# Entry of a hybrid encoder's last stage: where its first normed tokens land, and the order of its loads

### Which function is being tuned?

```python
h = rms_norm(x, norm_g)
proj = h @ w_in                       # u | g_pool | q | k | v | g_na, 1024 columns each
pool_out = pool_mixer(u, w_pool, pool_scale) * silu(g_pool)
na_out = neighborhood_attention(q, k, v, rpb, meta_bias) * silu(g_na)
x = x + concatenate([pool_out, na_out]) @ w_out
y = rms_norm(x, final_g)              # meta tokens dropped
```

### What does the change do?

`HT3_0` changes places with `Wo2`: it now lies over the first value buffer `V0` of stage 2, whose last reader is the last unit of attention tile 12 (the last tile but one), and its load waits for that unit. `Wo2` takes the place of the stage 2 token buffer, so its load waits for the last `z` product and is issued at the start of stage 3, behind `Wg6`, `Wg7` and `Wo0`. The loads of the pool gate weights (`Wg0` to `Wg3`) are issued in tile 12 and no longer in tile 13. `HT3_0` and the windows of chunk 0 are issued one unit earlier in the last tile, ahead of `Wg4`, `Wg5`, `Wo1` and `Wo3`.

```diff
-        if t == NTL - 1 and fc == 1:
-            weights3((0, 1, 2, 3, 4, 5, 9, 10, 11), work, sg)
+        if t == NTL - 2 and fc == 1:
+            weights3((0, 1, 2, 3), work, sg)
+        if t == NTL - 1 and fc == 0:
             chunk_loads(sg, work, 0, 'pool')
+            weights3((4, 5, 9, 11), work, sg)
         if t == NTL - 1 and fc == 3:
             attention_loads(sg, work, 0)
...
-    weights3((6, 7, 8), work, sg)
+    weights3((6, 7, 8, 10), work, sg)
...
-        third += [('fgb', [128, D], F32, 60416), ('Wo2', [128, 4, 1024], BF16, 65536), ('Wo3', [128, 4, 1024], BF16, 73728)]
+        third += [('fgb', [128, D], F32, 60416), ('HT3_0', H1, BF16, 65536), ('Wo3', [128, 4, 1024], BF16, 73728)]
...
-        third += [('AB0', H1, BF16, 174016), ('HT3_0', H1, BF16, 182208)]
+        third += [('AB0', H1, BF16, 174016), ('Wo2', [128, 4, 1024], BF16, 182208)]
...
-            elif cb in (10, 11):
+            elif cb == 11:
                 q.wait_ge(*at['pv', 8 * 12 + 7, 1])
             else:
                 q.wait_ge(*at[z_end])
...
         def load_hidden(q, ci):
-            q.wait_ge(*at['z', 6, 7] if ci == 0 else at[z_end])
+            q.wait_ge(*at['pv', 8 * 12 + 7, 1] if ci == 0 else at[z_end])
```

### Where does the old version spend its time?

The page is one execution under the profiler, slowest core; times in us unless marked ns, Lnnn a source line. Parts: engine busy times, 40 slices in busy tenths (PEclk is TensorE's granted clock), DMA queues, the critical chain, the costliest instruction groups (busy, mean ns, idle before and its releaser), DMA issues.

```text
span 1731.9 us, 39553 instructions; the slowest of 8 cores (1698.9 to 1731.9 us)
## 1 busy us (share of the span) xinstructions
PE 1657.2 (96%) x14632; PEld 853.7 (49%) x14632; DVE 962.3 (56%) x1997; ACT 733.6 (42%) x1259; POOL 149.7 (9%) x250
## 2 busy tenths in 40 slices
PE   7999999999999988988999969999999999999998
PEld 3445454444455544555555634444444444444443
DVE  5344454443466655665676635655665566556654
ACT  4355543321466744655666732332333333332332
POOL 0021121112000000000122230000000000000000
PEclk9999999999999999999999989999999999999999
DMA  9799466665267585666543695552445244534421
GB/s 275 248 238 297 172 223 198 199 195 182 85 182 194 150 229 146 187 188 174 160 150 131 173 312 137 164 171 80 128 151 172 91 127 140 177 108 106 140 98 61
DMA packets 171987, 291.84 MB, mean 169 GB/s; under 512 B 72451, under 2 KB 102659, under 8 KB 163223
## 3 DMA queue, kind: packets, MB, share of 16 engines
q1 hardware_dynamic: 121367, 166.76, 32.3%
q0 software_dynamic: 37904, 95.48, 18.8%
q10 hardware_dynamic: 12528, 27.08, 4.8%
HBM read 197.70 MB, written 100.70 MB: 172 GB/s over the span
## 4 chain that ended last, share of the span: by engine, by line
PE 84%; DMA 7%; SPq 4%; ACT 2%; issue 2%; DVE 1%; POOL 0%; ACTq 0%; DVEq 0%; POOLq 0%
PE bankquad L1085 10%; PE bankpair L1111 10%; PE bankquad L1111 10%; PE bankpair L1085 9%; PE bankpair L1011 9%; PE bankpair L993 9%; PE bankquad L967 6%; PE bankpair L1068 4%; PE bankquad L956 4%; PE bankpair L956 3%; PE bankpair L967 2%; PE bankquad L1044 2%; DMA sb_STG<-tf 2%; PE bankpair L1066 2%; SPq L1559 2%
## 5 line engine op out<-in xcount | busy, mean ns | idle before, releaser
L1260 DVE TENSOR_TENSOR sb_PT<-sb_PT,sb_TF 128x768 bf16<-128x768 bf16 x320 | 155.5, 521 | 97.9 <-ACT sb_PT L1138 94.5
L1138 ACT ACTIVATE sb_PT<-bankquad 128x768 bf16<-128x768 f32 (+1 forms) x336 | 197.3, 669 | 13.6 <-ACT sb_Us L1146 10.7
L1011 PE MATMUL bankpair<-sb_Wz,sb_HT 128*128 128x512 bf16 x768 | 186.5, 387 | 15.0 <-ACT sb_Us L1146 6.0
L993 PE MATMUL bankpair<-sb_HT,sb_Wq 128*128 128x512 bf16 x768 | 185.0, 386 | 5.1 <-ACT sb_PT L1138 4.1
L1085 PE MATMUL bankpair<-sb_HT,sb_Wg 128*128 128x512 bf16 x768 | 179.2, 382 | 9.9 <-DMA sb_HT<-hT_s 9.9
L1085 PE MATMUL bankquad<-sb_HT,sb_Wg 128*128 128x512 bf16 x768 | 177.3, 382 | 0.0
L1111 PE MATMUL bankpair<-sb_Wo,sb_MIX 128*128 128x512 bf16 x768 | 169.7, 379 | 0.0
L1111 PE MATMUL bankquad<-sb_Wo,sb_MIX 128*128 128x512 bf16 x768 | 167.7, 379 | 0.0
L1217 ACT ACTIVATE sb_junk<-sb_Y 128x1024 bf16<-128x1024 f32 x48 | 50.7, 1057 | 263.3 <-DVE sb_Y L1382 263.3
L1138 ACT ACTIVATE sb_PT<-bankpair 128x768 bf16<-128x768 f32 (+1 forms) x112 | 80.6, 720 | 184.2 <-PE bankpair L1044 177.2
L1068 PE MATMUL bankpair<-sb_V,sb_PT 128*128 128x65 bf16 x2880 | 142.9, 194 | 0.2 <-issue 0.2
(11 more groups left out here) (136 smaller groups left out, 2111.7 us busy)
## 6 DMA issues: line engine op xcount, KB each, us to landing
sb_V<-v_s SPq DMA_DIRECT2D x224, 130.0 KB
sb_X<-xall SPq DMA_DIRECT2D x51, 512.0 KB, 5.8
sb_XR<-xall SPq DMA_DIRECT2D x48, 512.0 KB, 3.7
y<-sb_O POOLq DMA_DIRECT2D x48, 512.0 KB, 2.9
sb_HT<-hT_s SPq DMA_DIRECT2D x23, 1024.0 KB, 6.5
sb_KR<-kT_s SPq DMA_DIRECT2D x14, 1024.0 KB, 7.4
sb_UW<-u_s SPq DMA_DIRECT2D x54, 256.0 KB, 7.9
kT_s<-sb_KTs POOLq DMA_DIRECT2D x13, 1024.0 KB, 4.5
```

Of the source, the lines that this page charges most:

```text
L993: mm = pe.eng.matmul(banks[b][:, :], Wq[:, kc, fc * 128:(fc + 1) * 128], HT2[c % 2][:, kc, :], start=(kc == 0), stop=(kc == KC - 1))
L1011: mm = pe.eng.matmul(banks[b][:, :], src[:, kc, p0:p0 + 128], Wz[:, kc, cg * 512:(cg + 1) * 512], start=(kc == 0), stop=(kc == KC - 1))
L1138: act.eng.activation(out=weights_of(u, part), in_=src, func=AF.Exp, scale=0.125).then_inc(at['exp', u, part][0], 1)
L1260: dve.eng.tensor_tensor(out=p, in0=p, in1=e, op=ALU.mult).then_inc(at['p', u, part][0], 1)
```

### What were the times without the change?

| what | value |
|---|---|
| median of 3 runs | 1727.0 us (1724.35 to 1736.09) |
| span of the profiled execution, slowest core (core 1) | 1731.9 us |
| its own time | not listed apart; of the three times only 1736.09 us is above its span |
| spans of the 8 cores | 1698.9 to 1731.9 us |
| TensorE busy | 1657.2 us, 96% of the span |
| granted clock of core 1 / median of either die | 0.982 / 0.990 and 0.989 |
| chain that ended last | PE 84%, DMA 7%, sync queue 4%, ACT 2%, issue 2%, DVE 1% |
| HBM read and written | 197.7 MB and 100.7 MB, 172 GB/s over the span |

### What happened to the run time?

The kernel needs nearly the same time, 0.42% less.

The changed kernel takes 1723.7 us (median of 21 runs) against 1728.6 us before; the ratio is 0.9958, 95% interval 0.9943 to 0.9973: 0.42% faster, about 7 us.

The account below looks back on a forecast made before the run. The prediction took transfers to bound the entry of stage 3: 11.2 us of idle time and 2 us of low clock would go, about 1 us would stay, some 12 us in all. Forecast 1715 us, range 1707 to 1725, 8 times in 10.

Parts of the forecast that it names:

- the entry of the last stage was bound by transfers: Stage 3 entry: TensorE waits for transfers, busy 3.57 of 14.80 us; tokens and windows issued first should arrive before stage 2 ends.
- the forecast's 12 us: Stage 3 entry: 11.2 us idle and an estimated 2 us of low clock go, about 1 us between stages stays.
- the output weight block that is loaded later: Stage 3: the later fourth output block joins loads that the sixteen gate blocks ahead should cover; no cost expected.
- that the 2 MB of pool gate weights would fit into tile 12: Tile 12: 2 MB more, beside the last tile's values, expected to fit at DMA share 0.72, 209 GB/s.
- The rival named in the forecast: Tile 12: 2 MB do not fit, values and attention stores 10 us late; about 1735 us if entry still waits; no separate chance.

### Why was the prediction right in its number, and where a step failed?

The forecast was 1715 us, 12 us or 0.7% faster, with 1707 to 1725 us as its range; measured were 1723.7 us and 0.42%, some 7 us. Times by phase below are means over the eight cores of one profiled execution; tile 12 is the last attention tile but one of stage 2, and a ratio is a kernel's time over that of the kernel before.

- Right: the entry of the last stage was bound by transfers, and tokens issued ahead of the weights arrive in time. The gap between the last attention product and the first gate product went from 6.4 us to nothing, and the last stage itself from 695.6 to 692.8 us, since its first products no longer run at the low clock or wait for windows. Together 9.2 us; the forecast's 12 us came from one core with a gap of 9.9 us.
- Right: the output weight block that is loaded later costs nothing; no output product waits for it.
- Wrong: that the 2 MB of pool gate weights would fit into tile 12, judged by its DMA share of 0.72. This term was set to 0 and measures 6.3 us: 2.5 in that tile and 3.8 in the next. With these weights alone put back into the last tile, and the tokens still first, the kernel took 0.9899 of before, not 0.9958, and the two tiles were at 35.3 and 34.9 us again, 6.0 us less. With these weights alone moved in the kernel before, it took 0.9995, and the two tiles were 5.7 us longer than before.
- The rival named in the forecast, that values and attention stores come late in that tile and make the kernel slower, had the right place but not the means. No product of these two tiles waited for values. The values' loads, and behind them in the sync queue the eight transposing loads of the last stage's first attention blocks, were pushed back, so that the transposes ran together with the bulk loads of tokens and weights. On the core looked at, full DMA engines then moved 175 instead of 289 GB/s, and TensorE stood still for blocks of its own instructions: by 4.2 us more per core in the two tiles.

The main cause of the measured outcome, then: a gain of 9.2 us at the entry, less 6.3 us for moving 2 MB a tile sooner. That the time still fell inside the range, 1.3 us from its end, is luck in part: the forecast had this loss at 0, and it took two thirds of the gain.

Where the loss in the last tile comes from is shown less sharply. In the kernel that has the weights in the last tile, holding the transposing loads back until they meet the tokens brings the long tile back: 40.5 us instead of 34.9. (The time rose from 0.9899 to 1.0006 of before, but 5.0 us of that are in the last stage, where the change itself lost nothing.) In the changed kernel, taking the transposes out of the last tile brought it from 38.2 to 35.7 us; the tile's own attention stores left it with them. The 2.5 us of tile 12 are late instruction blocks too (standstills of 3.2 us there against 0.9), beside loads of values and weights; they were not isolated further.

The measured 7 us are more than the 2.9 us by which the mean core gained. The metric is the slowest core. In the runs behind the ratios it ended 13.6 to 13.9 us behind the mean of the cores with the kernel before (33 runs, timed beside the experiments), and 9.8 us with the changed kernel (12 runs), so some 4 us lie in the spread. In the profiled run before, the two slowest cores had the longest gaps, 9.9 and 11.3 us, and the two quickest 2.5 and 4.4; that the gaps made the spread fits, but was not tested.

The Trainium skill, page "DMA: Bandwidth & Descriptors", section "Queues, rings and completion order", says that each DMA engine serves its queues in turn, a packet at a time. An instruction block of 16 KB that took 8.1 us in full engines, where the median is 1.0 us, agrees with its having to share them; the turns themselves no run here shows. The Trainium skill, page "Runtime: NRT & Kernel Launch", section "Instruction fetch mechanics", says that the sequencer fetches blocks of 16 KiB over its own DMA queue, and that the cost of a block is mostly hidden. The size of the blocks and a queue of their own agree with the trace. That the cost is hidden does not hold beside other traffic: with an unread 4 MB copy in a quiet tile, that tile went from 41.8 to 51.7 us.

### What carries over to other kernels?

A DMA share below 1 is not free room: a load moved there also shifts what stands behind it in the other queues, so look at what those transfers will then run beside. Where transposing loads meet bulk transfers in a stage with many short products, as here, try keeping them apart and look at that stage's time, not only at the total. When TensorE stands still inside a run of products, with no semaphore to wait for, look at the instruction queue's transfers before the data.

### What did the runs show of the hardware?

- TensorE can be starved of instructions. Beside an unread copy of 4 MB it stood still for up to 11.5 us at a time, in a run of products without a semaphore; so it does not depend on the data that the traffic carries. In the last two tiles such standstills, ending 1.2 to 1.8 us after a 16 KB block of the instruction queue had landed, sum to 2.7 us per core before the change and 6.9 after it. On cores with every record they stand at one fixed step of 256 instructions, 21 of 23 in the changed kernel.
- Transposing loads and bulk loads slow each other. Held back to meet 1 MB of tokens and the loads behind it, eight transposes landed after 28.0 us (median) instead of 4.4, and the tokens after 16.3 us instead of 7.8, at a full share with 157 GB/s instead of 308 (one core).
- The granted clock falls in such a standstill: after 5.83 us without a product it was 0.52 over the next 3.6 us, nearly all at the lower of the two levels (1.2 GHz), and eight `z` products took 3.54 us instead of 1.89.
